# Splitting five of eight weight blocks into high and low parts in two projections of a hybrid decoder layer

## The chip, the cores and the metric

The kernel runs on the 8 cores of one Trainium2 chip. Each core has TensorE (PE in the profile; its weight loads are PEld), VectorE (DVE), ScalarE (ACT), GpSimd (POOL) and SyncE (SP), which issues the DMAs. The metric is the device time of the slowest core, in microseconds (us), lower is better. There is no exchange between cores: each computes 128 of the 1024 tokens from the inputs alone.

## What is computed

One layer of a decoder with two branches side by side, a gated linear attention and a latent attention, whose outputs are gated, added and projected; then a layer norm, a gated feed-forward part with a short convolution, and a second layer norm. The part that the change touches is this one (reference, cut):

```python
y_gla = (o * jax.nn.silu(g_og)) @ w_gla_o[l]
y_mla = _mla_attention(q_nope, q_rope, k_nope, k_rope, v) @ w_mla_o[l]
mixed = (jax.nn.sigmoid(gate_a) * y_gla + jax.nn.sigmoid(gate_b) * y_mla) @ w_out[l]
h = _layernorm(DN_ALPHA * h + mixed, ln1_g[l], ln1_b[l])
u = h @ w_up[l]
```

`w_mla_o` and `w_out` are 1024 x 1024; all is float32.

## The kernel before

A core works on its 128 tokens and two more ahead of them (for the convolution): NQ = 130 columns. Its weights come as one stream of slabs, 128 partitions x 1024 columns of float32 (512 KB), each of eight blocks of 128 x 128, in the order in which TensorE uses them. `PLAN`, written out by `make_plan`, is that order: a list of steps with a name and a number. Each engine walks the same list and does its own part of every step; what one must wait for in another is counted by semaphores.

The steps around the change are, in this order: `pv` and `sm` (the last attention values and sums), `go` 4 to 6, `uv` 6 and 7, `go` 7, then `mo` 0 to 7 (the latent output, one step for each tile of 128 output rows, moving operand `mla_o`), `wo` 0 to 7 (the output projection, moving operand `sig_a`), with `ln1m` behind `wo` 4 and `ln1s`, `ln1v`, `ln1e` (the norm) behind `wo` 7, then 44 steps `up`.

A float32 block can be multiplied whole (L799), or split: ScalarE casts the block to a high part in a rounded float32 format (`mix_high`, L1046), VectorE subtracts that from the block and leaves a low part in bf16 (`mix_low_v`, L1468). TensorE then does one matmul of the high part against the high and low part of the moving operand side by side (260 columns, L796), and one of the low part against a bf16 copy of the moving operand (130 columns, L803). The two halves of the 260 columns are added afterwards: ScalarE copies the second half out (`second`), VectorE adds it to the first (`add_halves`). `MIX` says how many of the eight blocks of a slab are split in which projection; `mo` and `wo` are not in it, so all their blocks are whole. `up` has 4.

Splitting a slab ahead of its use is part of the steps too: `AHEAD` gives for each step how far ahead (`LOOK` = 3 slabs here) the split must have come, and ScalarE and VectorE do it in their own order, before or after their other work of the step (`mixed_last`). They wait for the slab to land, and for the place that the parts go to (`mix_free`). SyncE issues the slabs into a ring of buffers in order; a buffer of a slab in `mo`, `wo` and `up` is free when TensorE has used the slab (`raw_used`). Twelve buffers are in use from `mo` on.

In a step `mo`, VectorE multiplies the tile with `sig_b` (L1618) and adds it to `sig_a` (L1620); the first step of `wo` waits for these sums one by one (`ready`). In a step `wo`, VectorE adds the tile to the residual `own_x` (L1626, L1624), GpSimd sums up the tiles for the norm's mean and squares (`norm_sums`), and from step 5 on ScalarE squares each residual tile (L1253). At `ln1m` VectorE takes the mean of the first four tiles (`ln_mean`, L1640) and shifts all tiles by it (L1644, L1646); in its order the splits of the first two slabs of `up` stand ahead of that.

## Time and profile before

| | |
|---|---|
| median of 3 runs | 479.04 us (478.42 to 479.54) |
| the profiled execution | 475.32 us |
| its span on the slowest core, core 4 | 473.4 us |
| spans of the eight cores | 467.2 to 473.4 us |
| PE busy | 448.3 us (95%) |
| DVE busy | 311.7 us (66%) |
| ACT busy | 254.7 us (54%) |
| POOL busy | 47.2 us (10%) |

The profile is that of core 4 where no other core is named. Times in a row count from the first instruction. A row of a timeline merges like instructions that follow each other. Busy times are an average over the whole run, so what a change in one stage is worth is read from the rows of that stage. A matmul's end is modelled; the distance between the starts of two rows is the better measure of what the matmuls cost.

### The profile page before, as it was taken

How to read it: one execution, taken by the hardware profiler on the slowest of the kernel's cores; microseconds unless marked ns; L12 is line 12 of the kernel's file. 1: busy time of each engine (PE TensorE's matmuls, PEld its weight loads, DVE VectorE, ACT ScalarE, POOL GpSimd, SP SyncE). 2: the span in 40 equal slices, each digit the busy share in tenths (PEclk: the TensorE clock that was granted, in tenths of full speed). 3: DMA queues.
4: the chain of work that ended last, by engine and by line, in shares of the span. 5: the costliest groups of instructions: out<-in, count | busy, mean ns of one | idle time of the engine just before them, and what ended most of it. 6: DMA issues, size and time to landing. Idle time of an engine off the chain costs nothing.

```text
span 473.4 us, 10870 instructions; the slowest of 8 cores (467.2 to 473.4 us)
## 1 busy us (share of the span) xinstructions
PE 448.3 (95%) x3617; PEld 417.4 (88%) x3617; DVE 311.7 (66%) x557; ACT 254.7 (54%) x521; POOL 47.2 (10%) x88
## 2 busy tenths in 40 slices
PE   8799999989999999999999999999989999998973
PEld 4588768888999999999899998999969999998972
DVE  2358669968566545535477978623366888887984
ACT  3335799635654444528464372300247888888743
POOL 0000200000000000000000000000112444443320
PEclk9999999999999999999999999999999999999997
DMA  7984021068367666545812000479966999999501
GB/s 211 245 272 130 2 89 44 1 182 308 129 199 223 220 218 215 181 134 174 317 44 90 10 37 1 135 242 307 341 268 204 312 326 354 349 322 326 219 0 47
DMA packets 26295, 87.91 MB, mean 186 GB/s; under 512 B 2768, under 2 KB 5072, under 8 KB 26240
## 3 DMA queue, kind: packets, MB, share of 16 engines
q1 hardware_dynamic: 24672, 85.47, 53.9%
q10 hardware_dynamic: 1568, 1.74, 1.6%
q8 instruction: 31, 0.51, 0.4%
q14 instruction: 24, 0.20, 0.2%
HBM read 86.67 MB, written 0.52 MB: 184 GB/s over the span
## 4 chain that ended last, share of the span: by engine, by line
PE 61%; DVE 12%; issue 9%; ACT 8%; DMA 6%; ACTq 1%; POOL 1%; DVEq 0%; SPq 0%; POOLq 0%
PE psum_all L799 13%; PE psum_all L691 10%; PE psum_all L693 10%; PE psum_all L692 10%; PE psum_all L796 9%; PE psum_all L803 4%; DMA raw_r<-w_own 4%; DVE s_max L1574 2%; DMA raw<-xT 2%; ACT conv_v L1295 1%; DVE conv_g L1715 1%; ACT mix_hi_latent L1046 1%; DVE psum_all L1496 1%; DVE p_lo L1591 1%; DVE s_sum L1594 1%
## 5 line engine op out<-in xcount | busy, mean ns | idle before, releaser
L691 PE MATMUL psum_all<-x_hi,ws_hi 128*128 128x512 f32 x112 | 44.9, 401 | 3.2 <-DVE x_lo L1360 3.2
L693 PE MATMUL psum_all<-x_lo,ws_hi 128*128 128x512 f32 x112 | 44.3, 395 | 0.0
L692 PE MATMUL psum_all<-x_hi,ws_lo 128*128 128x512 f32 x112 | 44.2, 395 | 0.0
L691 PE MATMUL psum_all<-att_hi,ws_hi 128*128 128x260 f32 x128 | 36.8, 288 | 0.1
L692 PE MATMUL psum_all<-att_hi,ws_lo 128*128 128x260 f32 x128 | 36.2, 283 | 0.0
L693 PE MATMUL psum_all<-att_lo,ws_hi 128*128 128x260 f32 x128 | 36.2, 283 | 0.0
L796 PE MATMUL psum_all<-parts,mix_hi_own 128*128 128x260 f32 x194 | 31.3, 294 | 0.0
L1318 POOL TENSOR_TENSOR ln_first<-own_x 128x130 f32<-128x130 f32 (+1 forms) x2 | 1.7, 841 | 290.5 <-DVE own_x L1626 281.0
L691 PEld LDWEIGHTS psum_all<-x_hi,ws_hi 128*128 128x128 f32 x112 | 21.4, 191 | 9.6 <-issue 5.1
L1038 ACT CAST ws_hi<-raw 128x1024 fp32r<-128x1024 f32 x13 | 13.7, 1050 | 27.8 <-PE psum_all L693 20.4
L1363 DVE TENSOR_TENSOR ws_lo<-raw,ws_hi 128x1024 fp32r<-128x1024 f32 x13 | 15.9, 1223 | 16.2 <-ACT ws_hi L1038 16.2
L796 PEld LDWEIGHTS psum_all<-parts,mix_hi_own 128*128 128x128 f32 x194 | 25.5, 189 | 0.1
L693 PEld LDWEIGHTS psum_all<-x_lo,ws_hi 128*128 128x128 f32 x112 | 21.4, 191 | 4.6
L692 PEld LDWEIGHTS psum_all<-x_hi,ws_lo 128*128 128x128 f32 x112 | 21.5, 192 | 4.5
L691 PEld LDWEIGHTS psum_all<-att_hi,ws_hi 128*128 128x128 f32 x128 | 24.1, 188 | 0.3 <-issue 0.3
L693 PEld LDWEIGHTS psum_all<-att_lo,ws_hi 128*128 128x128 f32 x128 | 24.1, 189 | 0.0
L692 PEld LDWEIGHTS psum_all<-att_hi,ws_lo 128*128 128x128 f32 x128 | 24.1, 188 | 0.0
L1468 DVE TENSOR_TENSOR mix_lo_own<-raw,mix_hi_own 128x1024 bf16<-128x1024 f32 (+2 forms) x22 | 22.6, 1035 | 2.0 <-ACT mix_hi_own L1046 1.9
L1552 DVE COPY z_sb<-psum_all 128x260 f32<-128x260 f32 x8 | 3.4, 428 | 30.6 <-PE psum_all L693 30.6
L1046 ACT CAST mix_hi_latent<-raw_r 128x512 fp32r<-128x512 f32 (+2 forms) x10 | 6.9, 686 | 24.5 <-DMA raw_r<-w_own 24.5
L1046 ACT CAST mix_hi_own<-raw 128x1024 fp32r<-128x1024 f32 (+2 forms) x22 | 19.7, 904 | 0.2 <-DMA raw<-w_own 0.2
L1574 DVE TENSOR_REDUCE s_max<-scores 128x260 f32<-128x2080 f32 x4 | 15.6, 3893 | 5.8 <-ACT scores L1206 5.8
(359 smaller groups left out, 1312.1 us busy)
## 6 DMA issues: line engine op xcount, KB each, us to landing
raw<-w_own SPq DMA_DIRECT2D x69, 512.0 KB, 5.3
raw_r<-w_own SPq DMA_DIRECT2D x34, 512.0 KB, 7.9
raw_ws<-w_own SPq DMA_DIRECT2D x27, 512.0 KB, 9.2
raw<-xT SPq DMA_DIRECT2D x7, 512.0 KB, 8.3
raw<-x_tok SPq DMA_DIRECT2D x7, 512.0 KB, 3.2
raw<-w_win SPq DMA_DIRECT2D x6, 512.0 KB, 5.7
raw_parts<-w_own SPq DMA_DIRECT2D x4, 512.0 KB, 5.5
raw_mix<-w_own SPq DMA_DIRECT2D x4, 512.0 KB, 9.6
```

The costliest lines, as they stand in the source:

```text
L691: pe.matmul(ps_out, w_h, m_h, start=start, stop=False)
L692: pe.matmul(ps_out, w_l, m_h, start=False, stop=False)
L693: return pe.matmul(ps_out, w_h, m_l, start=False, stop=stop)
L796: pe.matmul(ps(t)[:, 0:2 * width], mix_hi[place][:, b, :], mixed[k][0], start=k == 0, stop=False)
L799: mm = pe.matmul(ps(t)[:, cols], raw_of(("own", s))[:, b * P:(b + 1) * P], moving[k], start=k == 0, stop=ends and not split and k == n - 1)
L803: mm = pe.matmul(ps(t)[:, cols], mix_lo[place][:, b, :], mixed[k][1], start=False, stop=ends and k == split[-1][0])
L1038: A.copy(ws_hi[split_slot(slab)][:, :, :], raw_of(slab)[:, :].rearrange("p (k c) -> p k c", k=KT)).then_inc(sm["split_hi"], 1)
L1046: A.copy(mix_hi[MIX_PLACE[m]][:, 0:MIX_COUNT[s], :], mix_raw(s)).then_inc(sm["mix_hi_ok"], 1)
L1295: A.activation(conv_v[i % 2][:, :], u, ACT.Identity, bias=prm("conv_b", fc), scale=w).then_inc(sm["id_ok"], 1)
L1363: V.tensor_tensor(ws_lo[i][:, :, :], raw_of(slab)[:, :].rearrange("p (k c) -> p k c", k=KT), ws_hi[i][:, :, :].bitcast(F32), ALU.subtract) ...
L1468: V.tensor_tensor(mix_lo[MIX_PLACE[m]][:, 0:n, :], mix_raw(s), mix_hi[MIX_PLACE[m]][:, 0:n, :].bitcast(F32), ALU.subtract).then_inc(sm["mi ...
L1574: V.tensor_reduce(s_max[:, :], scores[n % 2][:, :, :].rearrange("p j c -> p c j"), axis=AX, op=ALU.max).then_inc(sm["max_ok"], 1)
```

## The change

`MIX` gets entries for `mo` and `wo`: five of eight blocks of each of their 16 slabs are split. The moving operands get their parts: `m_parts` and `m_parts_b` for the first five tiles of `mla_o`, written by ScalarE, VectorE and GpSimd during `go` 4, and `w_parts` and `w_parts_b` for the first five tiles of `sig_a`, tile by tile during `mo`. In `mo`, ScalarE copies out the second half of each tile (`m_sum`), VectorE adds the halves and multiplies with `sig_b`, and the addition to `sig_a` goes from VectorE to GpSimd. In `wo`, VectorE adds the second half of each tile in an operation of its own. The split parts of these slabs get four places (two that `up` uses too, one beside the old keys, one in the old scores), and `up`'s first slab takes another place than before. The diff, with TensorE's part first, then ScalarE's, GpSimd's (ahead of `norm_sums(1)`) and VectorE's:

```diff
-MIX = {"cq": 6, "q": 6, "og": 8, "ga": 8, "gb": 8, "up": 4, "dna": 6, "dn": 8}
+MIX = {"cq": 6, "q": 6, "og": 8, "ga": 8, "gb": 8, "mo": 5, "wo": 5, "up": 4, "dna": 6, "dn": 8}
...
+        mix_place("scores", R2, 8)
         stages = [(FIRST_OWN, ("own6_0", "own6_1", "own6_2", "x0", "x1", "x2", "x3")),
-                  (UP_SLAB, ("own8_0", "own8_1", "factors", "keys")),
+                  (MO_SLAB, ("own8_0", "own8_1", "factors", "keys")),
+                  (UP_SLAB, ("latent0", "latent1", "keys", "scores")),
...
         def mixed_last(name):
-            return name in ("wo", "dn", "ln1e", "ln2e")
+            return name in ("mo", "wo", "dn", "ln1e", "ln2e")
...
                 elif name == "mo":
                     if n == 0:
                         pe.wait_ge(*free(tile("uv", MH - 1)))
-                    own(t, own_cols, [mla_o[:, k, :] for k in range(MH)]).then_inc(sm["mm"], 1)
+                        pe.wait_ge(sm["m_lo_ok"], 1)
+                        pe.wait_ge(sm["m_bf_ok"], 1)
+                    own(t, own_cols, [mla_o[:, k, :] for k in range(MH)],
+                        [(m_parts[:, k, :, :], m_parts_b[:, k, :]) for k in range(SPLIT_K)]).then_inc(sm["mm"], 1)
                 elif name == "wo":
                     def ready(k, part):
-                        return (sm["mixed"], k + 1) if n == 0 else None
-                    own(t, own_cols, [sig_a[:, k, :] for k in range(KT)], None, ready).then_inc(sm["mm"], 1)
+                        if n:
+                            return None
+                        return (sm["mixed"], k + 1) if k >= SPLIT_K else (sm["w_lo_ok" if part == "f32r" else "w_bf_ok"], k + 1)
+                    own(t, own_cols, [sig_a[:, k, :] for k in range(KT)],
+                        [(w_parts[:, k, :, :], w_parts_b[:, k, :]) for k in range(SPLIT_K)], ready).then_inc(sm["mm"], 1)
...
+                elif name == "go":
+                    if n == 4:
+                        A.copy(m_parts[:, :, 0, :], mla_o[:, 0:SPLIT_K, :]).then_inc(sm["m_hi_ok"], 1)
+                elif name == "mo":
+                    if n >= 2:
+                        ac.wait_ge(sm["mo_ok"], n - 1)
+                    second(t, m_sum[n % 2][:, :])
+                    if 1 <= n <= SPLIT_K:
+                        ac.wait_ge(sm["mixed"], n)
+                        A.copy(w_parts[:, n - 1, 0, :], sig_a[:, n - 1, :]).then_inc(sm["w_hi_ok"], 1)
...
+            po.wait_ge(sm["sum_ok"], GROUPS)
+            po.wait_ge(*free(tile("uv", SPLIT_K - 1)))
+            nc.gpsimd.tensor_copy(m_parts_b[:, :, :], mla_o[:, 0:SPLIT_K, :]).then_inc(sm["m_bf_ok"], 1)
+            for n in range(KT):
+                po.wait_ge(sm["mo_ok"], n + 1)
+                add(sig_a[:, n, :], sig_a[:, n, :], sig_b[:, n, :], ALU.add).then_inc(sm["mixed"], 1)
+                if n < SPLIT_K:
+                    po.wait_ge(sm["mixed"], n + 1)
+                    nc.gpsimd.tensor_copy(w_parts_b[:, n, :], sig_a[:, n, :]).then_inc(sm["w_bf_ok"], 1)
...
+                    if n == 4:
+                        ve.wait_ge(sm["m_hi_ok"], 1)
+                        V.tensor_tensor(m_parts[:, :, 1, :], mla_o[:, 0:SPLIT_K, :], m_parts[:, :, 0, :].bitcast(F32), ALU.subtract).then_inc(sm["m_lo_ok"], 1)
                 elif name == "mo":
...
-                    V.tensor_tensor(sig_b[:, n, :], ps(t)[:, 0:NQ], sig_b[:, n, :], ALU.mult).then_inc(sm["ev_v"], 1)
+                    s = m_sum[n % 2][:, :]
+                    add_halves(t, s, s)
                     ve.wait_ge(*free(t))
-                    V.tensor_tensor(sig_a[:, n, :], sig_a[:, n, :], sig_b[:, n, :], ALU.add).then_inc(sm["mixed"], 1)
+                    V.tensor_tensor(sig_b[:, n, :], s, sig_b[:, n, :], ALU.mult).then_inc(sm["mo_ok"], 1)
+                    if 1 <= n <= SPLIT_K:
+                        k = n - 1
+                        ve.wait_ge(sm["w_hi_ok"], n)
+                        V.tensor_tensor(w_parts[:, k, 1, :], sig_a[:, k, :], w_parts[:, k, 0, :].bitcast(F32), ALU.subtract).then_inc(sm["w_lo_ok"], 1)
                 elif name == "wo":
                     ve.wait_ge(*made(t))
+                    res = own_x[:, n, :]
                     if n > SHIFT_TILES:
-                        V.tensor_tensor(own_x[:, n, :], ps(t)[:, 0:NQ], own_x[:, n, :], ALU.add).then_inc(sm["ev_v"], 1)
+                        op(V.tensor_tensor(res, ps(t)[:, 0:NQ], res, ALU.add))
                     else:
-                        V.scalar_tensor_tensor(own_x[:, n, :], own_x[:, n, :], ALPHA, ps(t)[:, 0:NQ], ALU.mult, ALU.add).then_inc(sm["ev_v"], 1)
+                        op(V.scalar_tensor_tensor(res, res, ALPHA, ps(t)[:, 0:NQ], ALU.mult, ALU.add))
+                    V.tensor_tensor(res, ps(t)[:, NQ:2 * NQ], res, ALU.add).then_inc(sm["ev_v"], 1)
```

How the instructions stand, at three places. A row has the line, the operation, what it writes and reads (with buffer numbers) and the size.

VectorE, at the end of `go` and the beginning of `mo`. Before: `sig_a` of `go`, then a product and an addition for each tile of `mo`.

```order
L1594 TENSOR_REDUCE s_sum_61<-scores1_95 128x260
L1612 TENSOR_TENSOR sig_a_87<-psum_all,sig_a_87 128x130
L1599 TENSOR_TENSOR lat_o_82<-psum_all,rinv_59 128x260 x2
L1612 TENSOR_TENSOR sig_a_87<-psum_all,sig_a_87 128x130 x4
L1618 TENSOR_TENSOR sig_b_88<-psum_all,sig_b_88 128x130
L1620 TENSOR_TENSOR sig_a_87<-sig_a_87,sig_b_88 128x130
```

The same place in the changed kernel, from the last tile of `go` on: `m_sum` is a tile's sum of halves, `w_parts` the remainder of a mixed tile, `mix_lo` the split of a slab.

```order
L1649 TENSOR_TENSOR sig_a_93<-psum_all,sig_a_93 128x130
L1514 TENSOR_TENSOR m_sum0_90<-psum_all,m_sum0_90 128x130
L1660 TENSOR_TENSOR sig_b_94<-m_sum0_90,sig_b_94 128x130
L1505 TENSOR_TENSOR mix_lo_keys_180<-raw_r3_0_141,mix_hi_keys_179 128x640
L1514 TENSOR_TENSOR m_sum1_91<-psum_all,m_sum1_91 128x130
L1660 TENSOR_TENSOR sig_b_94<-m_sum1_91,sig_b_94 128x130
L1664 TENSOR_TENSOR w_parts_87<-sig_a_93,w_parts_87 128x130
L1505 TENSOR_TENSOR mix_lo_latent0_182<-raw_r3_1_142,mix_hi_latent0_181 128x640
```

The addition to `sig_a` has left VectorE; a remainder and a split of 640 columns have come into each tile.

GpSimd, where the sums of the norm begin. Before, they follow on work of the first stage (`ckv_sq`).

```order
L1336 TENSOR_TENSOR ckv_sq<-ckv_sq 128x512 x2
L1318 TENSOR_TENSOR ln_first<-own_x 128x130
L1319 TENSOR_TENSOR ln_first<-ln_first,own_x 128x130
L1320 TENSOR_TENSOR ln_first<-ln_first,own_x 128x130
L1322 TENSOR_TENSOR ln_sq_two<-ln_sq 128x260
```

In the changed kernel the last of five pairs of addition and copy, and three additions more, stand ahead of them.

```order
L1371 TENSOR_TENSOR sig_a<-sig_a,sig_b 128x130
L1374 CAST w_parts_b<-sig_a 128x130
L1371 TENSOR_TENSOR sig_a<-sig_a,sig_b 128x130 x3
L1346 TENSOR_TENSOR ln_first<-own_x 128x130
L1347 TENSOR_TENSOR ln_first<-ln_first,own_x 128x130
```

GpSimd has got the eight additions of the mixed tiles, which TensorE waits for in the first step of `wo`.

VectorE, from the fifth tile of `wo` to the sixth. Before:

```order
L1626 SCALAR_TENSOR_TENSOR own_x_52<-own_x_52,psum_all 128x130 x5
L1468 TENSOR_TENSOR mix_lo_latent0_176<-raw_r3_1_136,mix_hi_latent0_175 128x512
L1468 TENSOR_TENSOR mix_lo_latent1_180<-raw_r3_2_137,mix_hi_latent1_179 128x512
L1640 TENSOR_SCALAR ln_mean_127<-psum_all 128x130
L1644 TENSOR_TENSOR own_x_52<-own_x_52,ln_mean_127 128x650
L1646 SCALAR_TENSOR_TENSOR own_x_52<-own_x_52,ln_mean_127 128x390
L1624 TENSOR_TENSOR own_x_52<-psum_all,own_x_52 128x130
```

In the changed kernel, the fifth tile alone and what follows:

```order
L1671 SCALAR_TENSOR_TENSOR own_x_52<-own_x_52,psum_all 128x130
L1672 TENSOR_TENSOR own_x_52<-psum_all,own_x_52 128x130
L1505 TENSOR_TENSOR mix_lo_keys_180<-raw_r3_0_141,mix_hi_keys_179 128x640
L1505 TENSOR_TENSOR mix_lo_factors_178<-raw_r3_1_142,mix_hi_factors_177 128x512
L1505 TENSOR_TENSOR mix_lo_own6_0_160<-raw_r3_2_143,mix_hi_own6_0_159 128x512
L1686 TENSOR_SCALAR ln_mean_133<-psum_all 128x130
L1690 TENSOR_TENSOR own_x_52<-own_x_52,ln_mean_133 128x650
L1692 SCALAR_TENSOR_TENSOR own_x_52<-own_x_52,ln_mean_133 128x390
L1669 TENSOR_TENSOR own_x_52<-psum_all,own_x_52 128x130
L1672 TENSOR_TENSOR own_x_52<-psum_all,own_x_52 128x130
```

Each residual tile has two additions, the second dependent on the first, and a third split, that of the last slab of `wo`, stands ahead of `ln_mean`.

## Rows read from the trace of the kernel before

**Rows 1.** Windows: stretch and length, busy us (count) PE PEld DVE ACT POOL, PEclk, DMA share, GB/s

```profile
316.00:320.00 4.00, 4.00 (x38) 4.00 (x38) 1.18 (x4) 0.00 (x0) 0.00 (x0) 1.00 0.95 330
```

**Rows 2.** Chain of waits, core 4: start us, us, what

```profile
326.26 12.75 DMA raw_r<-w_own
```

**Rows 3.** Timeline of PE, mo to the norm: start us, us, what, count, idle before

```profile
315.25 5.54 PE L799 MATMUL psum_all<-mla_o,raw 128*128 128x130 f32 x48
...
329.58 5.54 PE L799 MATMUL psum_all<-sig_a,raw_ws 128*128 128x130 f32 x48
...
338.53 0.39 PE L988 MATMUL psum_all<-ln_first,consts_sb 128*128 128x130 f32 x2
...
345.68 0.46 PE L995 MATMUL psum_all<-ln_rest,consts_sb 128*128 128x130 f32 x2 [1.39 <-POOL ln_rest L1325]
...
347.30 0.39 PE L1007 MATMUL psum_all<-own_x,consts_sb 128*128 128x130 f32 x2
```

**Rows 4.** Timeline of DVE, last tile of mo to last of wo

```profile
329.85 0.29 DVE L1618 TENSOR_TENSOR sig_b<-psum_all,sig_b 128x130 f32<-128x130 f32 x1 [1.10 <-PE psum_all L799]
330.25 0.29 DVE L1620 TENSOR_TENSOR sig_a<-sig_a,sig_b 128x130 f32<-128x130 f32 x1
...
338.80 0.29 DVE L1626 SCALAR_TENSOR_TENSOR own_x<-own_x,psum_all 128x130 f32<-128x130 f32 x1 [1.50 <-PE psum_all L799]
...
339.93 0.69 DVE L1468 TENSOR_TENSOR mix_lo_latent<-raw_r,mix_hi_latent 128x512 bf16<-128x512 f32 x1 [0.23 <-ACT mix_hi_latent L1046]
340.54 0.28 DVE L1640 TENSOR_SCALAR ln_mean<-psum_all 128x130 f32<-128x130 f32 x1
...
342.41 0.29 DVE L1624 TENSOR_TENSOR own_x<-psum_all,own_x 128x130 f32<-128x130 f32 x1 [0.17 <-DVE own_x L1646]
...
346.49 0.28 DVE L1624 TENSOR_TENSOR own_x<-psum_all,own_x 128x130 f32<-128x130 f32 x1
```

**Rows 5.** Timeline of ACT, same stretch

```profile
339.14 0.62 ACT L1046 CAST mix_hi_latent<-raw_r 128x512 fp32r<-128x512 f32 x1 [0.61 <-DMA raw_r<-w_own]
...
346.87 0.31 ACT L1253 ACTIVATE ln_sq<-own_x 128x130 f32<-128x130 f32 x1 [1.16 <-DVE own_x L1624]
```

**Rows 6.** Timeline of PE, one tile of up (four blocks split)

```profile
363.09 0.71 PE L796 MATMUL psum_all<-parts,mix_hi_latent 128*128 128x260 f32 x4
363.64 1.05 PE L799 MATMUL psum_all<-own_x,raw 128*128 128x130 f32 x8
364.53 0.40 PE L803 MATMUL psum_all<-parts_b,mix_lo_latent 128*128 128x130 bf16 x4
364.74 0.72 PE L796 MATMUL psum_all<-parts,mix_hi_factors 128*128 128x260 f32 x4
```

**Rows 7.** Timeline of POOL: an addition in the first norm, one in the second

```profile
343.63 0.42 POOL L1323 TENSOR_TENSOR ln_sq_two<-ln_sq_two 128x130 f32<-128x130 f32 x1
...
446.97 1.26 POOL L1320 TENSOR_TENSOR ln_first<-ln_first,own_x 128x128 f32<-128x128 f32 x1 [0.43 <-DVE own_x L1635]
```

**Rows 8.** Timeline of DVE, beside the second of rows 7

```profile
446.74 1.22 DVE L1468 TENSOR_TENSOR mix_lo_branches<-raw,mix_hi_branches 128x1024 bf16<-128x1024 f32 x1
447.87 1.43 DVE L1468 TENSOR_TENSOR mix_lo_branches<-raw_r,mix_hi_branches 128x1024 bf16<-128x1024 f32 x1
```

**Rows 9.** Timeline of DVE on core 0, fifth tile of wo to the mean

```profile
333.62 0.29 DVE L1626 SCALAR_TENSOR_TENSOR own_x<-own_x,psum_all 128x130 f32<-128x130 f32 x1 [1.50 <-PE psum_all L799]
...
335.03 0.29 DVE L1640 TENSOR_SCALAR ln_mean<-psum_all 128x130 f32<-128x130 f32 x1
```

**Rows 10.** Timeline of PE, last projection, core 0 and then core 4

```profile
453.72 0.77 PE L796 MATMUL psum_all<-f_parts,mix_hi_latent 128*128 128x256 f32 x2 [2.62 <-DVE mix_lo_latent L1468]
...
459.19 0.47 PE L796 MATMUL psum_all<-f_parts,mix_hi_latent 128*128 128x256 f32 x2 [2.62 <-DVE mix_lo_latent L1468]
```

**Rows 11.** Windows behind these two gaps, core 0 and then core 4

```profile
453.40:456.90 3.50, 3.18 (x18) 3.02 (x19) 3.15 (x5) 1.08 (x3) 0.44 (x1) 0.51 0.00 0
...
458.90:462.40 3.50, 3.21 (x34) 3.10 (x35) 3.12 (x5) 1.09 (x3) 0.41 (x1) 1.00 0.00 0
```

11 lines of the change are left out of this document (9 added, 2 removed).

## The prediction, made before the changed kernel ran

> **What bounds the kernel now.** All 8 cores run the same program; the slowest, core 4, sets the time. I read the windows view first, in pieces of 4 us: where the change falls, TensorE is busy all the time at full clock, VectorE for 1.18 of 4.00 us, ScalarE and GpSimd not at all, and the DMA queue's share is 0.95 [rows 1]. So TensorE sets the pace there, beside a DMA that has nothing to spare, and the other three engines look free.
>
> The TensorE timeline gives the tile. Eight tiles of mo take 329.58 - 315.25 = 14.33 us, 1.79 each, 0.224 a block [rows 3]. They run without a gap into wo.
>
> Then the chain of waits asks whether a faster TensorE in mo and wo would end anything sooner. It does not go through their matmuls: it goes through a DMA of 12.75 us that lands at 339.01 [rows 2]. ScalarE casts that slab (slab 1 of up) at 339.14, after waiting for the DMA [rows 5], VectorE splits it at 339.93 and only then reaches ln_mean at 340.54 [rows 4]; matmuls of the norm start at 345.68 and 347.30 [rows 3]. TensorE's last tiles of wo lie beside this chain. From ln_mean on, everything up to the end is one chain into up, where TensorE is the bound again; what moves there moves the end by as much. So I price two places: when VectorE reaches ln_mean, and how long it takes from there to the last residual tile.
>
> **What a split block saves.** up already splits four of eight blocks. Four high parts take 363.64 - 363.09 = 0.55 us, four low parts 364.74 - 364.53 = 0.21 us [rows 6]: 0.192 a block for both, against 0.224 whole, so 0.032 saved. Five blocks: 0.16 a tile, 1.63 in place of 1.79. Thirteen tiles stand ahead of ln_mean's matmul at 338.53 [rows 3]: 2.08 us at most.
>
> **What it adds to VectorE and GpSimd in mo.** Before, a tile cost two operations of 0.29 us, the second 0.40 after the first [rows 4]. Now, in the order of the program: the two halves are added (0.29), the product follows at 0.40, then the remainder of the mixed tile before (0.29), then the split of a slab three tiles ahead. That split has 640 columns: 512 take 0.69 [rows 4] and 1024 take 1.22 [rows 8], so 0.82. Consecutive operations overlap by some 0.08 (447.87 against 446.74 + 1.22 [rows 8]). Laid end to end: sum at 0, product 0.40, remainder 0.61, split 0.82 to 1.64, next sum at 1.56. That fits under 1.63, barely.
>
> But the addition that was VectorE's second now stands on GpSimd, with a copy to bf16 behind it, and the two engines get in each other's way. The last projection shows it: a GpSimd addition takes 0.42 alone and 1.26 when it starts inside a VectorE split; it ends at 448.23, 0.27 after that split [rows 7, 8]. The next VectorE split then takes 1.43 in place of 1.22 [rows 8]. Here the sum starts 0.1 after the product, inside the remainder that ends at 0.90, so it ends at 1.17; the split behind it pays 0.21 and ends at 1.85. A tile then costs VectorE 1.77. The upper end: where the sum meets the split instead, ScalarE, which casts the mixed tile's high part ahead of the next slab, waits too, and I bound that at 1.92. I take 1.88, nearer the upper, since tile 0 has no remainder and its sum meets the split. So VectorE falls behind TensorE by 0.25 a tile over mo 0 to 5.
>
> On this collision the Trainium skill has a rule (SBUF — State Buffer, section "Who interferes with whom"): a VectorE operation with two SBUF inputs and a GpSimd operation that reads SBUF hold a shared port in turn, and the second is blocked until the first ends. It speaks against this change. By its letter the split would wait for the sum's whole 0.42 and the tile would cost 2.0, some 0.9 us more over six tiles, 482.1; the rows show 0.21, and the sum goes by the rows.
>
> **The joint between mo and wo.** Nothing ahead of mo changes that TensorE waits for: the split of mla_o and the first two slabs fall into an idle VectorE. Without a stall wo would start at 315.25 + 8 x 1.63 = 328.3 and want the last mixed tile after five high parts and two whole blocks, 1.14 later, at 329.4. VectorE's first sum is at 315.25 + 1.63 + 0.27 (pick-up, 329.85 against 329.58) + 0.3 (ScalarE's half, as a 130-column operation [rows 5]) + 0.1 = 317.55. The sum of tile 5 is at 317.55 + 5 x 1.88 = 326.95, that of tile 6 at 328.8, and that of tile 7, with a lighter tile between (1.35: no remainder, no copy), at 330.15. Its product ends at 330.85; GpSimd's addition meets a split of 0.82 and ends 0.27 behind it, at 331.8; TensorE has it at 331.9. That is 2.5 us late. Without any lag the same chain is 0.27 + 0.3 + 0.1 + 0.69 + 0.1 + 0.42 + 0.1 = 1.98 behind the last mo tile, 0.84 late. Term: 2.5, bounds 0.84 and 2.9. Tile 4 of wo then ends at -2.08 + 2.5 = +0.4 against before (bounds -1.24 and +0.8).
>
> **From that tile to ln_mean.** On core 4 VectorE took up tile 4 at 338.80 and ln_mean at 340.54, 1.74 later, the wait for the slab included; on core 0, where the slabs were there, 1.41 [rows 4, 9]. Now a tile has two additions (0.68), and three splits stand ahead of ln_mean, that of the last wo slab with 0.82 as well as two of 0.69. With the overlaps: 2.56. That is 0.82 more on core 4. ln_mean: +1.2. It can't come before 340.54 unless the slab lands sooner.
>
> **From ln_mean to the end of the norm.** Tiles 5 to 7 of wo are a chain between two engines: VectorE adds the tile (342.41), ScalarE squares it and casts a slab, VectorE splits it and takes the next tile, the last at 346.49; the last square ends at 347.18 [rows 4, 5]. Each tile has one dependent addition more, 0.39: 1.17 in all. The matmul on the last square stands 0.22 behind 347.30 [rows 3], so 0.2 of slack goes first: +0.97 (bounds 0.8 and 1.2). The slabs' casts and splits themselves are as before.
>
> Sum: 1.2 + 0.97 = +2.2 us on core 4. Other cores have the 0.4 more of core 0's kind, but stand earlier. up keeps its six places for split slabs and its look ahead, so nothing is returned or lost behind the norm. The profiled execution took 475.32 us with a span of 473.4; the runs shown have a median of 479.04. I add the difference to the median: **481.2**.
>
> **The rivals.**
> - *The loops keep TensorE's pace* (no lasting collisions, 1.56 under 1.63). Tile 4 of wo ends 1.24 earlier, VectorE's longer way eats 0.82 of it, and ln_mean stays where the slab holds it; only the tail remains: +0.97, 480.0. If the slab lands 0.4 earlier, 479.6. For it: the two engines met only now and then before; the order has room of 0.07. Against it: rows 7 and 8, at each tile. This one is not slower by what counts; it decides if a collision costs less than 0.07. Chance 0.25.
> - *The clock falls in the norm.* TensorE's gap before 345.68 was 1.39 [rows 3]; with wo ending about as before and ln_mean 1.2 later it becomes some 2.5. In the last projection a gap of 2.62 is on both core 0 and core 4 [rows 10]; behind it core 0's granted clock is 0.51 for 3.5 us, so the 1.2 GHz level, and core 4's stays at 1.00, 2.4 GHz [rows 11]. A fall costs at most half of 3.5, 1.75; part of the time TensorE waits for VectorE anyway, so I put 0.8: 482.0, at most 483. Chance 0.15. [...]
> - *The gain comes through.* No stall at the joint, the slab lands over 1.3 us sooner because TensorE frees its buffers sooner, and the second additions hide: -2.08 + 0.82, 477.8. Against it: the DMA share of 0.95 [rows 1] and 12.75 us in the queue [rows 2] say that an earlier issue does not bring the slab sooner. Chance 0.05.
>
> That the blocks are not cheaper at all is ruled out by rows 6.
>
> **How the numbers follow.** Forecast 0.55, rivals 0.25, 0.15, 0.05. Range: down to the first rival with an earlier slab, 479.5; up to the forecast with the upper bounds (+0.4 at the joint, +0.2 in the tail) and part of the clock's price, 482.7. What a measurement here can tell from no change is about 0.2%, 0.96 us: 480.0 is just that, so of the first rival 0.19 counts as the same and 0.06 as slower; of the forecast's low edge 0.03 as the same. Faster 0.05, same 0.22, slower 0.73.
>
> **What would show it.** Tiles of mo at 1.63; GpSimd's additions on sig_a at 0.6 to 0.9 in place of 0.42, and VectorE's sums of mo over 1.63 apart; a wait of TensorE in the first tile of wo for GpSimd, 1 to 2.5 in all; ln_mean about 1.2 later against the start of mo (25.3 on core 4); pairs of additions 0.39 apart in the tail, and 1 us more from ln_mean to ln_rs. It is wrong if GpSimd's additions stay at 0.42, if ln_mean comes sooner than 25.3 behind the start of mo, or if the weights land sooner.

## The result, and the profile after

The changed kernel has a median of 481.70 us (480.65 to 482.71, 8 runs). Against the kernel before, run beside it, the ratio is 1.0077, 95% interval 1.0058 to 1.0096; a second comparison, below, gave 1.0068 (1.0039 to 1.0098). So it is slower by 3.3 to 3.7 us. The forecast was 2.2, with a range up to 3.7. The sign holds; the size was too low, because TensorE lost more at the joint between mo and wo than forecast and because its clock fell, to which the forecast's sum gives nothing. A few runs of most kernels were in a slower state of the chip, and the ratios, medians and averages from here on leave them out.

The profiled execution took 482.71 us, with a span of 481.2 on core 5 (471.1 to 481.2 over the cores). All rows below without a core's number are of core 5. TensorE's timeline of the changed kernel, mo to the norm (columns as in [rows 3]):

```profile
315.35 0.84 PE L807 MATMUL psum_all<-m_parts,mix_hi_latent 128*128 128x260 f32 x5
...
316.95 0.84 PE L807 MATMUL psum_all<-m_parts,mix_hi_latent 128*128 128x260 f32 x5
...
325.49 0.84 PE L807 MATMUL psum_all<-m_parts,mix_hi_scores 128*128 128x260 f32 x5 [0.28 <-DVE mix_lo_scores L1505]
...
329.46 0.89 PE L807 MATMUL psum_all<-w_parts,mix_hi_latent 128*128 128x260 f32 x5 [0.56 <-DVE mix_lo_latent L1505]
...
331.01 0.46 PE L810 MATMUL psum_all<-sig_a,raw_ws 128*128 128x130 f32 x2 [0.42 <-POOL sig_a L1371]
332.34 0.46 PE L810 MATMUL psum_all<-sig_a,raw_ws 128*128 128x130 f32 x2 [0.87 <-POOL sig_a L1371]
...
333.40 1.15 PE L807 MATMUL psum_all<-w_parts,mix_hi_latent 128*128 128x260 f32 x5
...
350.01 0.46 PE L1012 MATMUL psum_all<-ln_rest,consts_sb 128*128 128x130 f32 x2 [2.72 <-POOL ln_rest L1353]
```

A tile of mo takes 1.60 (316.95 - 315.35), not 1.79: the blocks got cheaper, by a little more than forecast. But TensorE waits for VectorE's splits at tile 6 and at the first tile of wo, and twice for GpSimd's sums in it. The last mixed tile is there at 332.34, 16.99 after the start of mo. wo starts after 14.11, against 14.33 before [rows 3]. Idle times count from modelled ends; by the starts, the first tile of wo takes 3.94 in place of 1.61. The gap ahead of the norm's second matmul has gone from 1.39 [rows 3] to 2.72.

VectorE's timeline shows the pace, and the two places behind it (columns as in [rows 4]):

```profile
317.61 0.29 DVE L1514 TENSOR_TENSOR m_sum<-psum_all,m_sum 128x130 f32<-128x130 f32 x1 [1.61 <-ACT m_sum L1159]
...
319.22 0.29 DVE L1514 TENSOR_TENSOR m_sum<-psum_all,m_sum 128x130 f32<-128x130 f32 x1
...
321.39 0.28 DVE L1514 TENSOR_TENSOR m_sum<-psum_all,m_sum 128x130 f32<-128x130 f32 x1
...
322.19 0.82 DVE L1505 TENSOR_TENSOR mix_lo_latent<-raw_r,mix_hi_latent 128x640 bf16<-128x640 f32 x1
...
323.82 0.56 DVE L1664 TENSOR_TENSOR w_parts<-sig_a,w_parts 128x130 fp32r<-128x130 f32 x1 [0.21 <-ACT w_parts L1277]
...
329.13 0.28 DVE L1514 TENSOR_TENSOR m_sum<-psum_all,m_sum 128x130 f32<-128x130 f32 x1
...
341.73 0.29 DVE L1671 SCALAR_TENSOR_TENSOR own_x<-own_x,psum_all 128x130 f32<-128x130 f32 x1 [0.20 <-PE psum_all L814]
...
342.65 0.82 DVE L1505 TENSOR_TENSOR mix_lo_keys<-raw_r,mix_hi_keys 128x640 bf16<-128x640 f32 x1 [0.23 <-PE psum_all L1005]
...
344.60 0.28 DVE L1686 TENSOR_SCALAR ln_mean<-psum_all 128x130 f32<-128x130 f32 x1
...
351.90 0.29 DVE L1672 TENSOR_TENSOR own_x<-psum_all,own_x 128x130 f32<-128x130 f32 x1
```

From the first sum of halves to the seventh, 317.61 to 329.13, are six tiles of 1.92 each, while TensorE needs 1.61. The distances alternate: 319.22 follows after 1.61, 321.39 after 2.17, and later they are 1.54 and 2.33. The row at 323.82 shows why every second one is long: the remainder waits for ScalarE's cast of the mixed tile, and then takes 0.56 in place of 0.29. That cast had waited for GpSimd's sum (ScalarE's timeline):

```profile
323.42 0.30 ACT L1277 CAST w_parts<-sig_a 128x130 fp32r<-128x130 f32 x1 [1.08 <-POOL sig_a L1371]
```

In VectorE's rows further down, tile 4 of wo is taken up at 341.73 and ln_mean at 344.60: 2.87, against 1.74 before [rows 4]. Behind ln_mean each residual tile has an addition more, the last at 351.90.

GpSimd's sums (same columns):

```profile
322.22 1.11 POOL L1371 TENSOR_TENSOR sig_a<-sig_a,sig_b 128x130 f32<-128x130 f32 x1 [0.60 <-DVE sig_b L1660]
...
323.76 0.47 POOL L1371 TENSOR_TENSOR sig_a<-sig_a,sig_b 128x130 f32<-128x130 f32 x1
...
331.30 0.90 POOL L1371 TENSOR_TENSOR sig_a<-sig_a,sig_b 128x130 f32<-128x130 f32 x1 [0.43 <-DVE sig_b L1660]
```

The sum at 322.22 began just behind VectorE's split at 322.19 and ended at 323.33, 0.32 behind that split, which took its 0.82. The one at 323.76 began ahead of VectorE's remainder at 323.82: the sum took 0.47, and the remainder 0.56 in place of 0.29. In these rows the one that begins second takes longer.

And TensorE's granted clock, the third figure from the end, in windows of 4 us behind these waits (columns as in [rows 1]):

```profile
329.40:333.40 4.00, 2.52 (x17) 1.99 (x17) 2.29 (x7) 1.25 (x3) 1.81 (x2) 1.00 0.97 336
333.40:337.40 4.00, 4.00 (x23) 3.93 (x24) 2.10 (x6) 1.42 (x2) 0.07 (x1) 0.57 1.03 338
...
349.50:353.50 4.00, 3.49 (x16) 2.52 (x17) 1.23 (x4) 1.43 (x5) 0.74 (x2) 0.66 0.60 243
463.00:467.00 4.00, 2.36 (x12) 2.20 (x13) 3.73 (x4) 2.26 (x4) 1.76 (x2) 0.55 0.00 0
```

1.00, the 2.4 GHz level, beside the waits in the first tile of wo; 0.57 right behind them; 0.66 behind the gap of 2.72; 0.55 behind a third gap, in the last projection, so mostly the 1.2 GHz level there. That third gap is this one:

```profile
464.64 0.77 PE L807 MATMUL psum_all<-f_parts,mix_hi_factors 128*128 128x256 f32 x2 [3.29 <-DVE mix_lo_factors L1505]
```

It was 2.62 before [rows 10]. Over the eight cores of this execution the clock fell behind the first tile of wo on four (0, 4, 5, 6), behind the gap of the first norm on seven (all but 3), and in the last projection on all. (Here and below, a fall is a drop of the granted clock to the 1.2 GHz level between mo and the end of the last projection; behind that, in the last norm, it falls on every core of every kernel.) Before, between mo and the end of the projection, it fell on three cores (0, 2, 5), all in the last projection.

A measure that leaves out when a core reaches mo (307 to 316 us, by the stages ahead) is the time from its first matmul of mo to its end. Before, it is 157.8 to 159.4 on the eight cores, 158.6 on average; after, 163.1 to 165.8, 164.2 on average. That is 5.6 more, where the medians differ by 3.7 at most: the profiled execution of before (475.32) is below its median of 479.04, and its latest core, 4, was one of five without a fall. Over the runs of after_again and of before beside it (next section) a core's span averages 476.0 against 471.5, 4.5 more, and the slowest core's 479.7 against 476.0, 3.8 more.

### The profile page after: what moved, and what is told of

It reads as the page before. It is cut to its first block, busy times and chain, and to the rows that moved or that the text cites. A ratio compares the mean times of both kernels' runs of the same rounds, so it can differ in the third digit from the quotient of the medians.

```text
span 481.2 us, 11079 instructions; the slowest of 8 cores (471.1 to 481.2 us)
## 1 busy us (share of the span) xinstructions
PE 450.3 (94%) x3617; PEld 417.9 (87%) x3617; DVE 328.2 (68%) x587; ACT 268.7 (56%) x551; POOL 56.9 (12%) x102
## 3 DMA queue, kind: packets, MB, share of 16 engines
q10 hardware_dynamic: 1568, 1.74, 1.7%
## 4 chain that ended last, share of the span: by engine, by line
PE 61%; DVE 13%; issue 9%; ACT 8%; DMA 3%; POOL 2%; ACTq 2%; DVEq 0%; SPq 0%; POOLq 0%
PE psum_all L810 12%; PE psum_all L702 10%; PE psum_all L807 10%; PE psum_all L704 10%; PE psum_all L703 10%; PE psum_all L814 5%; DVE s_max L1611 2%; DMA raw<-xT 2%; DMA raw_r<-w_own 2%; ACT conv_v L1323 2%; DVE conv_g L1761 1%; ACT mix_hi_latent L1063 1%; ACT mix_hi_factors L1063 1%; DVE p_lo L1628 1%; DVE s_sum L1631 1%
## 5 line engine op out<-in xcount | busy, mean ns | idle before, releaser
L702 PE MATMUL psum_all<-att_hi,ws_hi 128*128 128x260 f32 x128 | 36.8, 288 | 0.0
L1505 DVE TENSOR_TENSOR mix_lo_own<-raw,mix_hi_own 128x1024 bf16<-128x1024 f32 (+2 forms) x27 | 26.3, 980 | 2.1 <-ACT mix_hi_own L1063 2.0
L704 PEld LDWEIGHTS psum_all<-att_lo,ws_hi 128*128 128x128 f32 x128 | 24.1, 189 | 0.0
L702 PEld LDWEIGHTS psum_all<-att_hi,ws_hi 128*128 128x128 f32 x128 | 24.1, 188 | 0.0
L703 PEld LDWEIGHTS psum_all<-att_hi,ws_lo 128*128 128x128 f32 x128 | 24.1, 188 | 0.0
L1063 ACT CAST mix_hi_own<-raw 128x1024 fp32r<-128x1024 f32 (+2 forms) x27 | 23.1, 861 | 0.2 <-DMA raw<-w_own 0.2
L1380 POOL TENSOR_TENSOR f_sb<-conv_v,conv_g 128x128 f32<-128x128 f32 x22 | 15.0, 683 | 41.0 <-ACT conv_g L1314 41.0
```

The source lines that it names most:

```text
L702: pe.matmul(ps_out, w_h, m_h, start=start, stop=False)
L703: pe.matmul(ps_out, w_l, m_h, start=False, stop=False)
L704: return pe.matmul(ps_out, w_h, m_l, start=False, stop=stop)
L1063: A.copy(mix_hi[MIX_PLACE[m]][:, 0:MIX_COUNT[s], :], mix_raw(s)).then_inc(sm["mix_hi_ok"], 1)
L1380: nc.gpsimd.tensor_tensor(f_sb[:, i, :], conv_v[i % 2][:, :], conv_g[i % 2][:, :], ALU.mult).then_inc(sm["f_ok"], 1)
L1505: V.tensor_tensor(mix_lo[MIX_PLACE[m]][:, 0:n, :], mix_raw(s), mix_hi[MIX_PLACE[m]][:, 0:n, :].bitcast(F32), ALU.subtract).then_inc(sm["mi ...
```

## The experiments

Each kernel ran beside the kernel before on the same chip. "mo to end" is the measure just described, over the eight cores of the profiled execution; ln_mean and ln_rs are the two operations of VectorE with which the first norm begins and nears its end, so that the last two columns show where the time goes. The joint is the passage from mo to wo, the tail the stretch from ln_mean to the last squares of the norm.

| kernel | ratio to before (95%) | mo to end, mean (range) | mo to ln_mean | mo to ln_rs |
|---|---|---|---|---|
| before | 1 | 158.6 (157.8 to 159.4) | 25.0 to 25.6 | 32.6 to 33.2 |
| after | 1.0077 (1.0058, 1.0096) | 164.2 (163.1 to 165.8) | 27.7 to 29.3 | 36.8 to 38.6 |
| mo_only | 1.0030 (1.0012, 1.0049) | 159.9 (157.8 to 162.7) | 24.1 to 25.9 | 31.8 to 35.2 |
| wo_only | 1.0063 (1.0037, 1.0088) | 161.3 (160.3 to 162.3) | 26.3 to 26.4 | 34.8 to 35.8 |
| sum_vector | 1.0078 (1.0045, 1.0111) | 162.8 (161.5 to 164.8) | 27.0 to 28.6 | 36.1 to 37.7 |
| small_sum | 1.0072 (1.0046, 1.0098) | 162.4 (161.7 to 163.2) | 26.5 to 26.6 | 35.3 to 36.1 |
| warm_all | 1.0009 (0.9971, 1.0047) | 161.3 (161.2 to 161.6) | 27.6 to 27.7 | 36.4 to 36.7 |
| low_first | 1.0011 (0.9980, 1.0041) | 163.0 (162.2 to 164.5) | 27.0 to 28.5 | 35.7 to 38.0 |
| one_add | 1.0012 (0.9978, 1.0045) | 162.7 (159.4 to 164.4) | 27.0 to 28.5 | 34.7 to 36.9 |
| tail | 0.9995 (0.9959, 1.0030) | 161.5 (160.7 to 162.3) | 26.4 to 28.1 | 34.3 to 35.9 |
| after_again | 1.0068 (1.0039, 1.0098) | 164.1 (161.9 to 165.2) | 27.7 to 29.2 | 37.0 to 38.7 |
| after_best | 0.9957 (0.9925, 0.9990) | 158.4 (158.4 to 158.5) | 25.8 | 33.6 |
| before_tail | 0.9980 (0.9954, 1.0007) | 158.1 (157.1 to 158.7) | 23.8 | 31.8 |
| before_best | 0.9931 (0.9904, 0.9958) | 157.1 (157.0 to 157.2) | 23.8 | 31.8 |

The ratios of warm_all to tail have wide intervals; where a few tenths matter I go by the profiled cores, which are those of one execution of each kernel.

### One projection alone

**mo_only** splits mo, not wo:

```diff
-MIX = {"cq": 6, "q": 6, "og": 8, "ga": 8, "gb": 8, "mo": 5, "wo": 5, "up": 4, "dna": 6, "dn": 8}
+MIX = {"cq": 6, "q": 6, "og": 8, "ga": 8, "gb": 8, "mo": 5, "up": 4, "dna": 6, "dn": 8}
...
```

> Only the latent output (mo) is split; the output projection (wo) is whole as before the change. Theory of places (the time is lost in three places, each with its own price: the joint between mo and wo, the splits ahead of ln_mean, the tail of the norm): mo saves 8 x 0.18 = 1.4 us, VectorE has no remainder and keeps the pace of 1.61 a tile; the last mixed tile still goes over ScalarE, VectorE and GpSimd, so the first tile of wo waits some 0.8; ln_mean and the tail are as before the change (start of mo to ln_mean 24.5 to 25, ln_mean to the last square 6.3). In all -0.3 to -0.6 us against before, ratio 0.999. Rival (the clock decides): the wait in the first tile of wo alone lets the granted clock fall behind it, and the kernel is 0.5 to 1 us slower than before.

Measured: 1.0030, slower, where 0.999 was expected. TensorE and ScalarE of core 4:

```profile
331.09 4.05 PE L810 MATMUL psum_all<-sig_a,raw_ws 128*128 128x130 f32 x34 [0.28 <-POOL sig_a L1367]
...
346.51 0.46 PE L1011 MATMUL psum_all<-ln_rest,consts_sb 128*128 128x130 f32 x2 [2.19 <-POOL ln_rest L1349]
```

```profile
339.97 0.62 ACT L1062 CAST mix_hi_own<-raw_r 128x512 fp32r<-128x512 f32 x1 [0.84 <-DMA raw_r<-w_own]
```

The joint is nearly free: one wait of 0.28, and wo starts 12.9 after mo, not 14.3. On the four cores that reach mo early (1, 3, 5, 7) the gain is there: ln_rs 31.8 after the start of mo, 0.8 sooner than before. On the four others it is not. Their cast still waits for the slab; it starts 23.9 after the start of mo (339.97 less 316.10), and 23.9 before as well (339.14 [rows 5] less 315.25 [rows 3]): freeing the buffers sooner did not bring the slab sooner there. What TensorE gains is added to its gap, 2.19, and on those four the clock falls behind it. The rival, which had the clock decide, is nearer; but the place is the norm, not the first tile of wo. Some 1.0 more is lost between up and the second norm's mean (103.2 in place of 102.2 on core 1), which I did not follow.

**wo_only** splits wo, not mo:

```diff
-MIX = {"cq": 6, "q": 6, "og": 8, "ga": 8, "gb": 8, "mo": 5, "wo": 5, "up": 4, "dna": 6, "dn": 8}
+MIX = {"cq": 6, "q": 6, "og": 8, "ga": 8, "gb": 8, "wo": 5, "up": 4, "dna": 6, "dn": 8}
...
```

> Only the output projection (wo) is split; mo is whole as before the change, its additions to sig_a stay on GpSimd. Theory of places: TensorE waits some 0.6 us for the last mixed tiles and 0.5 more for the five separate waits of the low parts in the first tile of wo; the four tiles behind it give back 4 x 0.18; three splits ahead of ln_mean (+0.8 to 1.1) and the second additions in the tail (+1.2 to 1.5): +2.5 to 3 us against before, so nearly all of the loss of the whole change, and mo_only plus wo_only give about the whole. Rival (the joint decides, where VectorE falls behind in mo): without VectorE's lag most of the loss is gone, +1.5 us or less.

Measured: 1.0063, 3.0 us, as the theory of places had it. GpSimd keeps the additions to `sig_a` in this kernel. TensorE and VectorE of core 1:

```profile
323.97 0.46 PE L810 MATMUL psum_all<-sig_a,raw_ws 128*128 128x130 f32 x2 [0.55 <-POOL sig_a L1358]
```

```profile
331.67 0.29 DVE L1653 SCALAR_TENSOR_TENSOR own_x<-own_x,psum_all 128x130 f32<-128x130 f32 x1 [0.20 <-PE psum_all L814]
...
334.22 0.28 DVE L1668 TENSOR_SCALAR ln_mean<-psum_all 128x130 f32<-128x130 f32 x1
...
340.85 0.29 DVE L1651 TENSOR_TENSOR own_x<-psum_all,own_x 128x130 f32<-128x130 f32 x1
```

The wait for the last sum is 0.55. Tile 4 to ln_mean is 2.55 (331.67 to 334.22): the splits. ln_mean to the last tile is 6.63, against 5.95 before [rows 4]. So wo alone costs more than mo alone, though mo has as many split blocks. But the two do not add up to the whole: by the averages of the table mo_only loses 1.3 and wo_only 2.7, together 4.0, where the changed kernel loses 5.6. The joint is where they differ. Tile 4 of wo is taken up 0.8 sooner than before in mo_only (22.7 after the start of mo) and 0.2 to 0.3 later in wo_only (23.8 to 23.9); in the changed kernel it is 1.2 to 1.3 later on the cores whose clock did not fall there (24.8). Of the three, only that kernel has the pace of 1.92 in mo and split blocks in wo that wait for it.

### What sets the pace in mo

**sum_vector** puts the addition back on VectorE:

```diff
-                po.wait_ge(sm["mo_ok"], n + 1)
-                add(sig_a[:, n, :], sig_a[:, n, :], sig_b[:, n, :], ALU.add).then_inc(sm["mixed"], 1)
...
+                    ve.wait_ge(sm["mo_ok"], n + 1)
+                    V.tensor_tensor(sig_a[:, n, :], sig_a[:, n, :], sig_b[:, n, :], ALU.add).then_inc(sm["mixed"], 1)
```

> The addition to sig_a goes back from GpSimd to VectorE, all else as in the changed kernel. Theory (collisions of GpSimd's additions with VectorE's splits set the pace of 1.92 us a tile in mo): VectorE has one dependent operation more (0.39), but its remainder and split no longer meet the addition; pace 1.75 to 1.93, and the last mixed tile comes 0.6 earlier, so the first tile of wo ends 0.6 to 1.5 earlier and the time is 0.6 to 1.5 us below the changed kernel. Rival (VectorE has simply too much work): pace 1.93 or more, 2.0 with the copies on GpSimd, and the time stays within 0.3 us of the changed kernel.

Measured: 1.0078, no gain by the ratio. VectorE's sums of core 1, and TensorE's wait in the first tile of wo:

```profile
318.26 0.29 DVE L1512 TENSOR_TENSOR m_sum<-psum_all,m_sum 128x130 f32<-128x130 f32 x1
...
320.20 0.29 DVE L1512 TENSOR_TENSOR m_sum<-psum_all,m_sum 128x130 f32<-128x130 f32 x1
```

```profile
330.93 0.46 PE L810 MATMUL psum_all<-sig_a,raw_ws 128*128 128x130 f32 x2 [1.25 <-DVE sig_a L1660]
```

They are 1.94 apart, with no alternation, and no VectorE operation is longer than alone; GpSimd's copies to bf16, which still meet the splits, take 0.96, but delay nothing on VectorE. So the rival's pace came: VectorE has 1.94 of work a tile without waiting for GpSimd, and 1.92 with GpSimd's help. The last mixed tile comes 0.3 sooner (330.93, 16.7 after the start of mo on core 1), TensorE waits in one piece of 1.25, and the clock falls behind it on four cores again. The average from mo to the end is 1.4 below the changed kernel's all the same, mostly by the last projection, which is 1.3 shorter: the gap there is 2.6, and the clock falls on two cores in place of eight. Why that gap is longer in the changed kernel was not found. 0.3 is gained at the joint and 0.3 between tile 4 and ln_mean (2.54), and 0.6 lost between the two norms.

**small_sum** cuts GpSimd's additions and copies to 2 of 130 columns; the other 128 columns of the mixed tiles are left out, so its results are not the layer's:

```diff
-                add(sig_a[:, n, :], sig_a[:, n, :], sig_b[:, n, :], ALU.add).then_inc(sm["mixed"], 1)
+                add(sig_a[:, n, 0:2], sig_a[:, n, 0:2], sig_b[:, n, 0:2], ALU.add).then_inc(sm["mixed"], 1)
...
-                    nc.gpsimd.tensor_copy(w_parts_b[:, n, :], sig_a[:, n, :]).then_inc(sm["w_bf_ok"], 1)
+                    nc.gpsimd.tensor_copy(w_parts_b[:, n, 0:2], sig_a[:, n, 0:2]).then_inc(sm["w_bf_ok"], 1)
```

> GpSimd's additions to sig_a and its copies to bf16 in mo cover 2 of 130 columns only, so the mixed tiles are left out for the rest; waits and order stay. Theory of collisions: VectorE's sums of mo come at TensorE's pace of 1.61, TensorE's wait at the joint falls to 0.3 to 0.8 us in all, and start of mo to ln_mean is 1.5 to 2.5 us shorter than in the changed kernel; the tail of the norm stays as it is there. Rival (ScalarE's and VectorE's own work sets the pace): the sums stay over 1.8 us apart and ln_mean comes less than 0.6 us sooner.

Measured: 1.0072; ln_mean 1.1 sooner, pace 1.79 (VectorE's sums from 311.09 to 321.80 on core 2), so between the two theories. GpSimd on core 2, and the split of VectorE beside the first row:

```profile
315.42 0.84 POOL L1372 TENSOR_TENSOR sig_a<-sig_a,sig_b 128x2 f32<-128x2 f32 x1 [0.70 <-DVE sig_b L1661]
...
316.96 0.20 POOL L1372 TENSOR_TENSOR sig_a<-sig_a,sig_b 128x2 f32<-128x2 f32 x1 [0.38 <-DVE sig_b L1661]
```

```profile
315.40 0.81 DVE L1506 TENSOR_TENSOR mix_lo_latent<-raw_r,mix_hi_latent 128x640 bf16<-128x640 f32 x1
```

Two columns take 0.20 alone and 0.84 when they begin inside a split; they end at 316.26, where the split ends at 316.21. The size of the sum hardly matters: it waits for VectorE's operation to end. On this GpSimd's rows agree with the Trainium skill (SBUF — State Buffer, section "Who interferes with whom": the operation that comes second is blocked until the first has ended), and so does the remainder of the changed kernel that took 0.56 behind a sum. The smaller kernel did not take the collision away, then, only the sum's own 0.27.

### The clock, and the low parts

**warm_all** fills TensorE's three waits:

```diff
+                        if ready and mixed and n == KT and k >= n - 2:
+                            bank_of = tile("wo", 1)
+                            claim(bank_of)
+                            for _ in range(2 if k == n - 2 else 4):
+                                pe.matmul(ps(bank_of), mix_lo[place][:, 0, :], mix_lo[place][:, 0:4, :], start=True, stop=True)
                         wait_for(k, "f32r")
...
+                        pe.wait_ge(*mix_low(MIX_AT[UP_SLAB]))
+                        for _ in range(9):
+                            pe.matmul(ps(bank_of), mix_lo[place][:, 0, :], mix_lo[place][:, 0:4, :], start=True, stop=True)
                     pe.wait_ge(sm["ln_rest_ok"], stage)
...
+                        if s == DOWN_SLAB + 19:
+                            bank_of = tile("dn", KT - 1)
+                            claim(bank_of)
+                            for _ in range(12):
+                                pe.matmul(ps(bank_of), f_b[:, 0, :], f_b[:, 0:4, :], start=True, stop=True)
```

> The changed kernel, with matmuls into a free bank, used for nothing, where TensorE waits: 2 and 4 ahead of the last two blocks in the first tile of wo, 9 ahead of the first matmul on ln_rest in the first norm, 12 ahead of the slab in the last projection that comes late. Theory (beside the longer chains, falls of the granted clock behind these waits are a large part of the loss): no granted clock of half speed between mo and the end of the last projection; the first tile of wo to ln_mean as on the cores without a fall (start of mo to ln_mean 27.7 on all cores), ln_rs 0.4 sooner, ln2's mean to the end 20.2 in place of 21.4; the time 1.5 to 3 us below the changed kernel, ratio to before 1.002 to 1.005. Rival (behind the waits the chains of VectorE set the end, whatever TensorE's clock): less than 0.6 us, ratio 1.007 or more.

Measured: every core takes 161.2 to 161.6 from mo to its end, 2.9 less than in the changed kernel on average. The same windows, on core 1:

```profile
332.00:336.00 4.00, 3.87 (x37) 3.67 (x37) 2.33 (x6) 1.46 (x2) 0.28 (x1) 1.00 0.98 322
...
349.00:353.00 4.00, 3.46 (x19) 1.70 (x17) 2.65 (x7) 1.48 (x5) 0.00 (x0) 1.00 0.72 293
...
463.00:467.00 4.00, 4.00 (x46) 3.87 (x45) 2.15 (x4) 0.58 (x2) 0.00 (x0) 1.00 0.02 4
```

1.00 at all three places. This gives the price of each fall. Tile 4 of wo is taken up 1.0 to 1.6 later on the cores of the changed kernel with a fall behind the first tile than on those without. On its cores 1, 2 and 7, whose first fall is the one in the norm, ln_rs comes 0.6 to 0.9 later than in warm_all (0.3 to 0.5 later than on core 3, whose clock did not fall there). From the second norm's mean to the end it is mostly 21.4 (21.3 to 22.5), here 19.9. The ratio, 1.0009, is lower than the 1.002 to 1.005 expected, within its interval.

With no fall in the way, the chain can be read term by term:

```profile
339.72 0.29 DVE L1686 SCALAR_TENSOR_TENSOR own_x<-own_x,psum_all 128x130 f32<-128x130 f32 x1 [0.20 <-PE psum_all L824]
...
342.59 0.29 DVE L1701 TENSOR_SCALAR ln_mean<-psum_all 128x130 f32<-128x130 f32 x1
```

```profile
350.73 0.46 PE L1043 MATMUL psum_all<-ln_sq,consts_sb 128*128 128x130 f32 x2
```

Core 1 starts mo at 315.01. Tile 4 of wo is at 339.72, 24.71 after; 23.55 before (338.80 [rows 4] less 315.25): +1.16. Tile 4 to ln_mean: 2.87, +1.13. ln_mean to the matmul on the last square, 350.73: 8.14, against 6.98 (0.22 behind 347.30 [rows 3], less 340.54): +1.16. In sum +3.45, of which 0.36 come back behind the norm: 161.24 in all, against 158.15 on core 4 before, both without a fall: +3.1.

**low_first** moves the low parts in the first tile of wo, with one wait in place of five:

```diff
+                    if early:
+                        pe.wait_ge(sm["w_bf_ok"], len(split))
+                        for k, b in split:
+                            pe.matmul(ps(t)[:, cols], mix_lo[place][:, b, :], mixed[k][1], start=False, stop=False)
                     for k, b in whole:
                         wait_for(k, "f32r")
...
-                    for k, b in split:
+                    for k, b in () if early else split:
```

> In the first tile of wo TensorE does the five low parts, behind one wait in place of five, ahead of the three whole blocks, so that they lie in the time in which it waits for the last mixed tiles. Theory (the five waits and the low parts stand behind the last mixed tile and cost 0.76 us there in place of 0.27): the second tile of wo starts 0.6 sooner after the start of mo (17.4 to 17.5 in place of 18.06 on cores whose clock doesn't fall), and the time is 0.4 to 0.8 us below the changed kernel. Rival: TensorE's earlier end is eaten by the three splits ahead of ln_mean, which comes less than 0.2 sooner.

The changed kernel first, TensorE of core 3, whose clock did not fall here; then low_first, core 1:

```profile
325.07 0.46 PE L810 MATMUL psum_all<-sig_a,raw_ws 128*128 128x130 f32 x2 [0.87 <-POOL sig_a L1371]
325.37 0.64 PE L814 MATMUL psum_all<-w_parts_b,mix_lo_latent 128*128 128x130 bf16 x5
326.13 0.83 PE L807 MATMUL psum_all<-w_parts,mix_hi_latent 128*128 128x260 f32 x5
```

```profile
328.28 0.46 PE L812 MATMUL psum_all<-w_parts_b,mix_lo_latent 128*128 128x130 bf16 x5
...
330.46 0.46 PE L815 MATMUL psum_all<-sig_a,raw_ws 128*128 128x130 f32 x2 [0.87 <-POOL sig_a L1374]
330.80 0.83 PE L807 MATMUL psum_all<-w_parts,mix_hi_latent 128*128 128x260 f32 x5
```

In the changed kernel the last mixed tile's block starts at 325.07 and the next tile at 326.13, 1.06 later; its five low parts, each behind a wait of its own that was long fulfilled, take 0.76 (325.37 to 326.13). In low_first, behind one wait, the five take 0.30 (328.28 to 328.58). That they stand at another place there is not the reason: in the second tile of the changed kernel, at the end of the tile but without waits, they take 0.26 (327.47 to 327.73 on core 3). In low_first, besides, nothing stands between the last mixed tile's block and the next tile, which starts 0.34 behind it (330.46 to 330.80), 17.35 after mo in place of 18.06, and ln_mean comes 0.7 sooner. The theory holds, the rival falls. The clock falls behind this tile on one core in place of four.

### The norm

**one_add** leaves out the second addition of each residual tile:

```diff
...
-                    V.tensor_tensor(res, ps(t)[:, NQ:2 * NQ], res, ALU.add).then_inc(sm["ev_v"], 1)
...
```

> Each residual tile of wo has one addition; the second halves of the tiles (the low parts of the moving operand) are left out. Theory (the second additions stand on the chain of the tail, one for each of tiles 4 to 7): ln_mean 0.3 to 0.4 sooner, ln_mean to ln_rs 1.1 to 1.5 shorter (7.6 to 8 in place of 9.1 to 9.6), the time 1.5 to 2 us below the changed kernel. Rival (the tail is set by ScalarE's squares and casts): under 0.5 us.

VectorE of core 7, the one core without a fall:

```profile
340.43 0.29 DVE L1671 SCALAR_TENSOR_TENSOR own_x<-own_x,psum_all 128x130 f32<-128x130 f32 x1 [0.59 <-PE psum_all L814]
...
342.58 0.28 DVE L1685 TENSOR_SCALAR ln_mean<-psum_all 128x130 f32<-128x130 f32 x1
...
350.28 0.29 DVE L1702 SCALAR_TENSOR_TENSOR ln_rs<-psum_all,ln_dev_sq 128x130 f32<-128x130 f32 x1 [1.19 <-PE psum_all L1028]
```

Tile 4 to ln_mean is 2.15 in place of 2.87, ln_mean to ln_rs 7.70 in place of 8.78: 1.8 us for four additions of 0.29. So the theory holds, with 0.7 ahead of ln_mean where 0.3 to 0.4 was expected. In this profile the clock fell behind the first tile of wo on the seven others, so the ratio says little.

**tail** changes the order on VectorE alone:

```diff
...
                 if mixed_last(name):
-                    for m in ahead(step):
+                    mine = ahead(step)
+                    if name == "wo" and n >= SHIFT_TILES:
+                        held[0] += [m for m in mine if MIXED[m] >= UP_SLAB]
+                        mine = [m for m in mine if MIXED[m] < UP_SLAB]
+                    for m in mine:
                         mix_low_v(m)
+                    if name == "wo" and n > SHIFT_TILES:
+                        some = held[0] if n == KT - 1 else held[0][:1]
+                        held[0] = held[0][len(some):]
+                        for m in some:
+                            mix_low_v(m)
```

> Another order on VectorE alone: ln_mean ahead of the splits of the first two slabs of up, and these two behind the additions of tiles 5 and 6, the third and the fourth behind tile 7, so that no residual tile waits for a cast. Theory (the order of the splits around the norm is what makes the second additions and the third split cost): ln_mean 1.2 sooner (26.4 after the start of mo), ln_mean to the last square 5 to 5.5 in place of 8, ln_rs 3 to 4 us sooner in all, the time 3 to 4 us below the changed kernel, within 0.2% of before. Rival (GpSimd's sums of squares or the clock set the norm's end): 1.5 us or less.

VectorE and GpSimd of core 5:

```profile
340.46 0.29 DVE L1687 TENSOR_SCALAR ln_mean<-psum_all 128x130 f32<-128x130 f32 x1
...
345.69 0.30 DVE L1673 TENSOR_TENSOR own_x<-psum_all,own_x 128x130 f32<-128x130 f32 x1
```

```profile
345.04 0.62 POOL L1353 TENSOR_TENSOR ln_rest<-own_x 128x130 f32<-128x130 f32 x1 [0.20 <-POOL ln_sq_two L1352]
```

ln_mean comes 1.2 sooner and the last tile 5.2 behind it in place of 7.3, as expected. ln_rs gains 2.1 to 2.5, not 3 to 4: now GpSimd's chain of sums is late (ln_rest at 345.04), so the rival has the next limit right, though its 1.5 us or less is too small: from mo to the end it is 2.7 less than in the changed kernel. No core's clock falls in the first norm any more.

### What the parts give together

**after_again** is the changed kernel, unchanged. **after_best** is low_first with 1 and 4 idle matmuls in the first tile of wo, 12 in the last projection, and tail's order. **before_tail** and **before_best** are the kernel before with tail's order, the second with the 12 matmuls as well.

> The changed kernel once more, beside the next three on the same chip. Ratio to before 1.004 to 1.009; the clock falls in the last norm on most cores, in the first tile of wo on some, and no core needs less than 163 us from the first matmul of mo to its end.

> The changed kernel with the low parts early in the first tile of wo, matmuls used for nothing in that tile (1 and 4) and ahead of the late slab in the last projection (12), and the order of VectorE's splits of the run called tail. Theory (joint, splits ahead of ln_mean, tail and clock are all of the loss, and each can be had back): the first matmul of mo to the end takes 158 to 159 us on all cores, as on the cores of before whose clock doesn't fall; time within 0.3% of before, ratio 0.997 to 1.002, and 2.5 to 5 us below after_again. Rival (what is taken from one place comes back in the next): less than 1.5 us below after_again.

> The kernel before with the same new order of VectorE's splits (ln_mean ahead of the splits of up's first slabs, the others behind tile 7). Theory (the order is good without the split of mo and wo too, GpSimd's sums then set the norm's end): ln_rs 0.8 to 1.2 sooner after the start of mo (31.5 to 31.8 in place of 32.6), 0.5 to 1 us faster than before. Rival (ln_mean stays where the slab and the matmul on the first sums hold it): within 0.3 us of before.

> before_tail with 12 matmuls used for nothing ahead of the late slab in the last projection. Theory (the gap of 2.6 there lets the clock fall on some cores in each execution, and these are mostly the slowest): no fall in that stage on any core, ln2's mean to the end 20.2 on all in place of 21.7 on some, and 0.8 to 1.5 us below before_tail, so the fastest of all, ratio 0.995 to 0.998. Rival: same as before_tail within 0.3 us.

after_again came as expected but for core 7, which needed 161.9: no fall in its last projection. after_best is 1.1% below it by the two ratios, 5.0 us by the medians (476.07 and 481.09), and every core takes 158.4 to 158.5; its ratio is a little better than the 0.997 to 1.002 expected. So joint, splits, tail and clock hold a loss as large as the whole one. But the new order helps the kernel before as well, so the fair comparison is with before_best. before_tail brings ln_rs 0.8 sooner, as expected, but its clock still falls in the last projection on five cores, and its ratio, 0.9980, is not clear of 1. before_best fills that wait (TensorE, core 1):

```profile
454.88 2.75 PE L792 MATMUL psum_all<-f_b 128*128 128x512 bf16 x12
```

No core's clock falls in the last projection; each takes 157.0 to 157.2, 1.0 less than in before_tail on average as expected, and the median is 474.52, the lowest of all (the ratio is below the 0.995 to 0.998 expected). With both kernels at their best, splitting mo and wo still costs 1.3 us (158.4 against 157.1): 0.5 up to tile 4, 1.4 from there to ln_mean, of which 0.6 come back behind it. The two ratios, 0.9957 and 0.9931, have intervals that overlap.

## Why the prediction was right or wrong

**What bounds the kernel: right for core 4, not for all.** There the chain over ln_mean decides, not the matmuls of mo and wo: in mo_only TensorE gained 0.8 us, and nothing came sooner on the cores where the slab holds ln_mean. On the four cores that reach mo early, ln_mean came 0.8 sooner with TensorE's tiles (24.1 after the start of mo, against 25.0), so there the matmuls did hold it.

**What a split block saves: right, slightly low.** 1.61 a tile in place of the 1.63 forecast.

**VectorE's pace in mo: near in size (1.88 forecast, 1.92 measured), wrong in its working, so the size is luck.** I let the split behind GpSimd's sum pay 0.21. The splits took 0.82 in every tile; it is GpSimd's sum that waits for the split, and VectorE then waits in every second tile for ScalarE's cast of what GpSimd has summed, and its remainder pays 0.27 behind GpSimd's next sum. Nor is the collision what could be saved: with the sum on VectorE the pace is 1.94. The reading of the Trainium skill's rule by its letter, 2.0 a tile, put the wait on the split as well.

**The joint between mo and wo: here the prediction failed.** Tile 4 of wo came 1.16 later, not 0.4, and outside the bounds given (-1.24 and +0.8). The last mixed tile was ready 16.99 after the start of mo, where my times gave 16.65 (331.9 less 315.25). From its block to the next tile the steps let 0.49 pass (one block and five low parts); it was 1.06, since each low part stood behind a wait of its own. low_first gave back 0.71. TensorE thus lost 3.5 us there in place of 2.5 (13 tiles save 2.3, and the tile is 1.16 late); this is without the clock.

**From tile 4 to ln_mean: too low.** 2.87 for 2.56 (+1.13 for +0.82). 0.23 of it is an idle time ahead of the first split, which the row at 342.65 puts down to the norm's first matmul; it is not there in wo_only (2.55), sum_vector (2.54) or one_add, though in the first two that matmul stands as close to tile 4. Why was not found. The cores of before that did not wait for a slab took 1.41, so for them the term is 1.46 more.

**The tail: near.** +1.16 for +0.97, within its bounds.

**The clock: the rival with 0.15 happened, in more places than I gave it.** The price in the first norm, 0.8, is about what warm_all shows (0.6 to 0.9), and the gap too (2.5 forecast, 2.72 measured). But I gave no price to the stall in the first tile of wo (1.0 to 1.6 on half of the cores) and took the last projection as unchanged, where the gap grew from 2.62 to 3.29 and the fall came on all cores. That the clock stays up was the largest error of the sum: the falls cost 2.9 us a core on average (164.2 less the 161.3 of warm_all), and some 0.5 before (158.6 less the 158.1 of its cores without one), where the chain itself lost 3.1 in place of 2.2. The reason for the small chance was one row, core 4's gap of 2.62 without a fall [rows 10, 11]; over the eight cores of before it was five without and three with. The Trainium skill's advice against long idle gaps (TensorE: Matmul & The Clock Gate, section "Why this matters for your kernels") is borne out by the rows: over the profiles of all these kernels, the clock fell behind a gap of 3.1 to 3.3 in the last projection on 39 of 40 cores. The shorter gaps were not safe either: behind one of 2.6 it fell on 27 of 48.

**After the norm: not quite as before.** 0.36 came back there. The other two rivals did not occur: the loops did not keep pace, and the gain did not come through, though mo_only shows its first half.

## What to carry to other kernels

Price a faster matmul by the chain that releases the next stage: here 0.18 us a tile were bought with work on three engines that had looked free on average and stood on that chain at the joint and in the norm. Where a first tile waits for data as it is made, put what is ready, with one wait for all of it, ahead of what is not. And count a wait of TensorE twice, once as it stands and once for the clock behind it; the cheapest gain found here is in neither the change nor its repair, but in 12 matmuls that keep TensorE busy and in four splits that moved behind the residual tiles.

## What was not expected of the hardware

- A GpSimd addition of 2 columns took 0.20 us alone and 0.84 when it began inside a VectorE split of 640 columns, which took its 0.82 all the same; a VectorE operation of 130 columns that began behind a GpSimd addition took 0.56 in place of 0.29.
- A fulfilled semaphore wait ahead of each of five 130-column bf16 matmuls made them cost 0.76 us, where they cost 0.30 behind one wait.
- Behind gaps of the same length, 2.6, in the same place the clock fell on two to seven of eight cores, by the kernel (two in sum_vector, seven in wo_only); behind 3.1 to 3.3 on all but one of 40.
- Matmuls used for nothing in three waits made all eight cores alike: 161.2 to 161.6 from mo to the end, where they were 163.1 to 165.8.
